# One attention block for prompt and requests, with the modulation products, in a layer on one core

### What is the reference?

```python
mod = jnp.einsum('bd,de->be', jax.nn.silu(c), P['w_ada']) + P['b_ada']
...
    if past is not None:                      # requests: the cache, then the own token
        sel_full = jnp.concatenate([sel_past.astype(q.dtype), sel_new], axis=1)
        win_cat = jnp.concatenate([win_buf.astype(q.dtype), win_new], axis=1)
...
# each branch (compressed blocks of 64, selected, window)
    logits = jnp.einsum('btkgd,bnkd->bkgtn', q, k) * NSA_SCALE + bias
    p = jax.nn.softmax(jnp.where(valid, logits, NEG_INF), axis=-1)
    o = jnp.einsum('bkgtn,bnkd->btkgd', p, v)
...
    gt = jax.nn.sigmoid(gates).reshape(B, T, 3, NSA_KV, NSA_G, 1)
    o = gt[:, :, 0] * o_cmp + gt[:, :, 1] * o_sel + gt[:, :, 2] * o_win
```

### What was edited?

Both attentions and the modulation become one block of 32 unrolled steps. A step takes both branches of one head and one chunk, with one instruction on VectorE for both where there were two, and the logits have two buffers of a step instead of four of a unit; the scores are one step ahead, and the modulation operand has one buffer instead of two. In each half of the steps one branch of the requests is worked off between the prompt's products. Their queries and weights lie in operands filled with zeros, so that the products of all requests and groups add up in one bank: a score product has 512 columns and gives all 64 rows, and a value product has 256 columns for both groups. The keys are turned a group at a time, and keys and values share a ring of four slots.

```diff
-def prompt_attention(nc, io, st):
+def attention(nc, io, st):
...
+    steps = [(g, kv, i) for g in range(G) for kv in range(KV) for i in range(NCH)]
+    N = len(steps)
+    HALF_N = N // 2
...
+        ada = ph.sb("ada", [P, KD, 256])
+        lg = ph.sb("lg", [P, 2, 2, TP])
+        KT = ph.sb("KT", [P, 2, TP])
+        qm = ph.sb("qm", [P, NB * 2 * (NR + G)])
+        PTm = ph.sb("PTm", [P, NPAGE, NB * (NR + H)])
...
+        pV = pL[0:NR, 256:512]
...
+        def slot_of(t):
+            return ring[:, t % 4 // 2, t % 2 * NPAGE:(t % 2 + 1) * NPAGE, :]
+        def arrived(t):
+            return 64 * (t // 4 + 1) if t < 16 else 256 + 16 * ((t - 16) // 4 + 1)
+        def consumed_at(n):
+            br, q = n // HALF_N, n % HALF_N
+            if q < NB:
+                return [16 * br + q]
+            if NB + 3 <= q < NB + 7:
+                return [16 * br + NB + 2 * (q - NB - 3) + k for k in range(2)]
+            return []
...
+            def load_kv(t):
+                br, c, b = t // 16, t // NB % 2, t % NB
+                if t >= 4 and (t - 4) // NB % 2 == 0:
+                    sp.wait_ge(kt_turned, SUB * ((t - 4) // 16) + 2 * ((t - 4) % NB) + 2 + START)
+                elif t >= 4:
+                    sp.wait_ge(used[t % 4], 2 * ((t - 4) // 16) + (t - 4) % NB // 4 + 1 + START)
+                if br == 0:
+                    for n in range(NPAGE):
+                        at = b * NPAGE + n
+                        page = sp.value_load(table[0:1, at:at + 1], min_val=0, max_val=39)
+                        sp.dma_start(slot_of(t)[:, n, :], io["cache_sel_kv"][0, bass.ds(page, 1), :, c].rearrange(
+                            "a t k d -> t (a k d)")).then_inc(kv_in[t % 4], 16)
+                else:
+                    sp.dma_start(slot_of(t), io["cache_win_kv"][0, b:b + 1, :, c].rearrange(
+                        "a (n t) k d -> t (a n) (k d)", n=NPAGE)).then_inc(kv_in[t % 4], 16)
+            def load_modulation(slot):
+                if slot:
+                    sp.wait_ge(ada_done, slot + START)
+                load_ada(sp, io, ada[:], FIRST // 2 + slot, ada_in)
...
+            for n in range(-2, N):
+                if n >= 0 and n % 2 == 0 and n // 2 + 1 < SLOTS:
+                    load_modulation(n // 2 + 1)
+                if n + 2 < N:
+                    for t in consumed_at(n + 2):
+                        load_kv(t)
...
+            def turn_keys(br, j):
+                J, t = SUB * br + j, 16 * br + j // KV
+                if j % KV == 0:
+                    pe.wait_ge(kv_in[t % 4], arrived(t) + START)
+                if J:
+                    pe.wait_ge(kt_kept[(J - 1) % 2], (J - 1) // 2 + 1 + START)
+                for n in range(NPAGE):
+                    last = pe.transpose(pK[:, n * P:(n + 1) * P], slot_of(t)[:, n, j % KV * P:(j % KV + 1) * P], ident)
+                last.then_inc(kt_turned, 1)
+            def request_scores(br, j):
+                J = SUB * br + j
+                if J == 0:
+                    pe.wait_ge(qm_ready, 2 + START)
+                if br and j == 0:
+                    pe.wait_ge(r_out, 1 + START)
+                pe.wait_ge(kt_kept[J % 2], J // 2 + 1 + START)
+                last = pe.matmul(pL[0:NR, :], qm[:, j * NR:(j + 1) * NR], KT[:, J % 2, :], start=(j == 0), stop=(j == SUB - 1))
+                last.then_inc(l_done, 1)
+            def request_turns(br):
+                pe.wait_ge(r_ready2, br + 1 + START)
+                if br == 0:
+                    pe.wait_ge(lq_ready, 1 + START)
+                    pe.transpose(pL[:, 256:256 + NR], lq[:], consts[0:NR, K_ID:K_ID + NR])
+                for n in range(NPAGE):
+                    last = pe.transpose(pL[:, n * NR:(n + 1) * NR], lr[:, n * P:(n + 1) * P], consts[0:NR, K_ID:K_ID + NR])
+                last.then_inc(r_turned, 1)
+            def request_values(br, b):
+                t = 16 * br + NB + b
+                if b == 0:
+                    pe.wait_ge(r_kept, br + 1 + START)
+                    if br == 0:
+                        pe.matmul(pL[0:NR, 0:P], PcT[:], st["vc_s"][:], start=True, stop=True)
+                pe.wait_ge(kv_in[t % 4], arrived(t) + START)
+                for n in range(NPAGE):
+                    last = pe.matmul(pV, PTm[:, n, b * NR:(b + 1) * NR], slot_of(t)[:, n, :],
+                                     start=(b == 0 and n == 0), stop=(b == NB - 1 and n == NPAGE - 1))
+                last.then_inc(used[t % 4], 1)
...
+            scores(0)
+            for n in range(N):
+                br, q = n // HALF_N, n % HALF_N
+                if n and n % NCH == 0:
+                    values(n // NCH - 1)
+                turn(n)
+                if n + 1 < N:
+                    scores(n + 1)
+                if q < NB:
+                    turn_keys(br, 2 * q)
+                if 0 < q <= NB:
+                    request_scores(br, 2 * q - 1)
+                if q == NB + 2:
+                    request_turns(br)
+                if n % 2 == 0:
+                    modulation(n // 2)
+                else:
+                    turn_modulation(n // 2)
+                if q < NB:
+                    turn_keys(br, 2 * q + 1)
+                    request_scores(br, 2 * q)
+                if NB + 3 <= q < NB + 7:
+                    for k in range(2):
+                        request_values(br, 2 * (q - NB - 3) + k)
+                if n < G:
+                    compressed(n)
+            values(N // NCH - 1)
+            pe.wait_ge(r_out, 2 + START)
+            pe.transpose(pK[:, 0:NR], acc[:], consts[0:NR, K_ID:K_ID + NR]).then_inc(out_turned, 1)
...
+            exps(0)
+            scale(0)
+            for n in range(N):
+                br, q = n // HALF_N, n % HALF_N
+                if n + 1 < N:
+                    exps(n + 1)
+                    scale(n + 1)
+                if n % 2 == 0:
+                    keep_modulation(n // 2)
+                if q < NB:
+                    keep_keys(br, 2 * q + 1)
+                if n < G:
+                    a.wait_ge(c_turned, n + 1 + START)
+                    a.activation(pcT[:, n], pCT, ACT.Copy).then_inc(c_kept, 1)
+                if n and n % NCH == 0:
+                    keep_values(n // NCH - 1)
+                if q == NB:
+                    a.wait_ge(r_max, br + 1 + START)
+                    a.activation(lr[:], lr[:], ACT.Exp, bias=mx[:, br:br + 1], accum_out=sx[:, br:br + 1]).then_inc(r_exp, 1)
+            keep_values(N // NCH - 1)
...
+            for k in range(KV):
+                v.tensor_copy(qm[:].rearrange("p (b x) -> p b x", b=NB)[:, :, k * (NR + G):k * (NR + G) + G],
+                              qT[:, k * G:(k + 1) * G, TP:T].rearrange("p h b -> p b h")).then_inc(qm_ready, 1)
...
+            for n in range(N):
+                br, q = n // HALF_N, n % HALF_N
+                keep(n)
+                if n + 1 < N:
+                    logits(n + 1)
+                if q < NB:
+                    keep_keys(br, 2 * q)
+                if n + 1 < N:
+                    factor(n + 1)
+                if n % 2:
+                    modulation(n // 2)
+                if n == 1:
+                    v.wait_ge(lq_exp, 1 + START)
+                    did(v.reciprocal(sx[:, 2:3], sx[:, 2:3]))
+                    v.tensor_scalar(lq[:], lq[:], sx[:, 2:3], gr[:, 0:1], ALU.mult, ALU.mult).then_inc(lq_ready, 1)
+                if q == NB:
+                    request_logits(br)
+                if q == NB + 1:
+                    request_weights(br)
+                if q == NB + 2:
+                    keep_weights(br)
+                if q == NB + 7:
+                    request_out(br)
...
-def request_attention(nc, io, st):
...
-                        prompt_attention(nc, io, st)
-                    request_attention(nc, io, st)
+                        attention(nc, io, st)
```

More of the change, by code:

```diff
@@ L1413, in _ @@
                     v.tensor_copy(st["vc_p"][:], pk[0:16, P:2 * P]).then_inc(outc, 1)
-def prompt_attention(nc, io, st):
-    consts, qT, kvT, obT = st["consts"], st["qT"], st["kvT"], st["obT"]
+def attention(nc, io, st):
+    consts, qT, kvT, obT, ring = st["consts"], st["qT"], st["kvT"], st["obT"], st["ring"]
     ident = consts[:, K_ID:K_ID + P]
-    NU = KV * 2 * NCH
-    RING = 4
+    steps = [(g, kv, i) for g in range(G) for kv in range(KV) for i in range(NCH)]
+    N = len(steps)
+    HALF_N = N // 2
     with Phase(nc, "att") as ph:
-        qs = ph.sb("qs", [P, KV, TP])
-        ada = [ph.sb(f"ada{b}", [P, KD, 256]) for b in range(2)]
+        ada = ph.sb("ada", [P, KD, 256])
         rows = ph.sb("rows", [NMOD, 256])
-        lg = ph.sb("lg", [P, RING, TP])
+        lg = ph.sb("lg", [P, 2, 2, TP])
         PT = ph.sb("PT", [P, 2, NCH, TP])
[L1430 to L1434, removed]
+        nm, sm, rc = (ph.sb(n, [P, 2, 2]) for n in ("nm", "sm", "rc"))
+        lc = ph.sb("lc", [P, G, NCH, KV, NBLK])
```

(262 more changed lines are left out.)

315 lines of the change are left out of this document (41 added, 274 removed).

### What did one profiled run look like?

One profiled execution on the slowest core, in us unless ns is written; L12 is line 12 of the kernel. 1 busy time (PEld: TensorE's weight loads), 2 busy tenths in 40 slices (PEclk: granted clock), 3 DMA queues, 4 the chain that ended last, 5 costly groups with the idle time before them and its releaser, 6 DMA issues. The chain is left out here.

```text
span 2029.3 us, 32107 instructions
## 1 busy us (share of the span) xinstructions
PE 1733.4 (85%) x12112; PEld 1548.5 (76%) x12112; DVE 774.5 (38%) x1481; ACT 552.0 (27%) x881; POOL 164.3 (8%) x184
## 2 busy tenths in 40 slices
PE   4898988988989899766588887888988699997996
PEld 2698888888888798656544443887988599997996
DVE  1254554455455213232254444233343633332223
ACT  2342333333233212100033332002122334432222
POOL 0012222131132101000000000000000000000000
PEclk9799999999898879867888888558999799998997
DMA  6322211221221143444531121652221233332221
GB/s 201 90 63 84 62 52 52 70 65 31 83 72 42 37 136 112 141 141 136 146 104 62 62 79 34 198 166 104 84 83 63 64 102 83 90 97 88 76 84 42
DMA packets 228637, 181.63 MB, mean 89 GB/s; under 512 B 8544, under 2 KB 221017, under 8 KB 228370
## 3 DMA queue, kind: packets, MB, share of 16 engines
q1 hardware_dynamic: 194558, 153.43, 25.1%
q10 hardware_dynamic: 34016, 27.36, 4.4%
HBM read 166.31 MB, written 23.02 MB: 93 GB/s over the span
## 5 line engine op out<-in xcount | busy, mean ns | idle before, releaser
L704 PE MATMUL dn_pg<-proj_xh,dn_wh 128*128 128x260 f32 x832 | 184.4, 298 | 6.9 <-DVE dn_wl L1003 6.9
L704 PE MATMUL dn_pg<-proj_xh,dn_wl 128*128 128x260 f32 x832 | 182.8, 296 | 0.0
L704 PE MATMUL dn_pg<-proj_xl,dn_wh 128*128 128x260 f32 x832 | 179.6, 294 | 0.0
L251 PE MATMUL gu_ps<-fh_xh,gu_wh 128*128 128x260 f32 x704 | 143.0, 284 | 19.1 <-DVE gu_wl L310 19.1
L251 PE MATMUL gu_ps<-fh_xh,gu_wl 128*128 128x260 f32 x704 | 142.9, 285 | 0.0
L251 PE MATMUL gu_ps<-fh_xl,gu_wh 128*128 128x260 f32 x704 | 142.7, 284 | 0.0
L704 PEld LDWEIGHTS dn_pg<-proj_xh,dn_wh 128*128 128x128 f32 x832 | 134.5, 195 | 9.1 <-DVE dn_wl L1003 8.4
L704 PEld LDWEIGHTS dn_pg<-proj_xh,dn_wl 128*128 128x128 f32 x832 | 134.3, 195 | 0.0
L704 PEld LDWEIGHTS dn_pg<-proj_xl,dn_wh 128*128 128x128 f32 x832 | 134.3, 195 | 0.0
L251 PEld LDWEIGHTS gu_ps<-fh_xh,gu_wh 128*128 128x128 f32 x704 | 109.7, 191 | 19.5 <-issue 19.5
L251 PEld LDWEIGHTS gu_ps<-fh_xh,gu_wl 128*128 128x128 f32 x704 | 109.5, 190 | 0.0
(11 more groups left out here) (472 smaller groups left out, 3516.2 us busy)
## 6 DMA issues: line engine op xcount, KB each, us to landing
all_ring<-in_w_gu SPq DMA_DIRECT2D x44, 512.0 KB, 5.0
all_ring<-in_w_in SPq DMA_DIRECT2D x32, 512.0 KB, 6.9
att_ada<-in_w_ada SPq DMA_DIRECT2D x16, 1024.0 KB, 5.3
fd_ring<-in_w_down SPq DMA_DIRECT2D x8, 1408.0 KB, 6.4
all_ring<-in_w_in SPq DMA_DIRECT2D x10, 1024.0 KB, 5.6
fr_ada<-in_w_ada SPq DMA_DIRECT2D x8, 1024.0 KB, 8.7
dn_xs<-in_w_in SPq DMA_DIRECT2D x16, 512.0 KB, 3.7
all_ring<-in_cmp_w ACTq DMA_DIRECT2D x16, 512.0 KB, 4.1
```

The source lines that it names most:

```text
L251: last = pe.matmul(self.ps[:, j, c, 0:HALF], w[:, j, k, :], x[:, k0 + k, c * HALF:(c + 1) * HALF], start=(k0 + k == 0 and w is self.wh and ...
L704: last = pe.matmul(pg[:, j, c, 0:HALF], w[:, j, k, :], x[:, k, c * HALF:(c + 1) * HALF], start=(k == 0 and term == 0), stop=(k == KD - 1 a ...
```

### How long did it take before?

| what | us |
|---|---|
| median of 3 runs | 2037.92 |
| the runs | 2026.79 to 2038.52 |
| the profiled execution's own time | 2030.68 |
| its span | 2029.3 |
| TensorE busy (PE) | 1733.4 |
| weight loads (PEld) | 1548.5 |
| VectorE busy (DVE) | 774.5 |
| ScalarE busy (ACT) | 552.0 |

### What happened to the run time?

Faster: a run takes 4.2% less time than it did.

The changed kernel takes 1948.07 us (median of 4 runs, 1944.88 to 1952.78) against 2033.6 us for the kernel before, run beside it: a ratio of 0.9584, with a 95% interval of 0.9544 to 0.9623, or 85.5 us less. The profiled execution has a span of 1946.1 us. The last product before the attention ends at 1017.2 (1011.4 before), and the first product of the mix stands at 1326.94 (1410.46 before). So this stretch takes 309.8 us where it took 399.1: 89.3 us less. What comes before it was 5.8 us longer in this execution, and what follows is as long as it was (618.8 and 619.1).

What follows compares the result with a forecast made beforehand. Steps were bound by TensorE (floor near 9.5 us) or their chain (about 8), so some 9.8 us each: 314 us plus 12 of prologue and end, 326 against 389. Gaining about 63 us gives 1970 us, range 1930 to 2005.

Steps and rivals of the forecast that it cites:

- the sum: TensorE's work in the new block: about 202 + 30 + 34 + 34 + 5 = 305 us.
- The chain of a step: Turn, copy, logits, exponential, factor, scale, turn in each prompt step, one step ahead: 7.5 us, about 8 with handoffs.
- handoffs: Passing work between engines in a step's chain: raises its 7.5 us to about 8 us.
- The key turns: TensorE's turning of the requests' keys, said to stay at 29.7 us in the new block.
- a better clock: A granted TensorE clock above the 0.62 of the old requests' stage, which may add some gain; no size given.
- the block 326 with its ends: The new attention block: 314 us of steps and 12 us of prologue and end, against 389 to the last request product.
- part of 12: The block's prologue and end together, put at 12 us.
- wide products: The requests' 64 score records of 512 columns and 128 value records of 256: about 34 us each group.
- The way to the other side: Strongest counter-case: buffers and queues expose the steps' chain, 12.5 us a step, ending about 2050 us; chance of slower 0.03.

### Why was the prediction right?

The forecast was 1970 us with a range of 1930 to 2005; the kernel takes 1948.07, 85.5 us less than before where about 63 were forecast. Direction and mechanism held: the waits that the overlap was to fill went about as forecast, and the excess is in TensorE's busy time, which the sum had too large.

**The main cause is that the requests' products stand in time that the prompt's steps would otherwise wait, at a TensorE that is thereby kept busy and faster.** With the same products in the same new block, but the requests' after the prompt's steps, the kernel took 2034.49 us: all of the gain was gone. The traces split the 89.8 us between the two blocks, which have the same 1174 TensorE records: 57.3 us less idle time, and 32.5 us because the same records are shorter, with a granted clock of 0.92 over the block against 0.85. Of the idle time 38.6 us are the steps' waits for scaled weights (58.5 against 19.9); most of the rest are waits of the requests' part for its own chain and its loads, which show when it stands alone.

From the kernel before to that run without the overlap, the stretch between the work ahead of the attention and the mix stayed as long as it was (399.1 and 399.6 us). TensorE's busy time in it fell from 329.0 to 307.5 us, and its idle time rose from 70.1 to 92.1: the new operands and the longer waits of the new steps cancelled. With the overlap it is 275.0 busy and 34.8 idle. The time at the lower level of the clock went from 163 us to 120 without the overlap and 50 with it.

Point by point:

- *The chain of a step was put at about 8 us: 7.5 of VectorE, ScalarE and turns, and a little for handoffs.* The length is right. With the prompt's steps alone, a step took 262.0 / 32 = 8.2 us, and TensorE waited 58.5 us for scaled weights. In the common block that wait is 19.9 us. But the three terms were only (95.6 + 80.9 + 31.4) / 32 = 6.5 us with the steps alone, so by this account handoffs were 1.7 us a step and not 0.5; that the two errors cancelled was luck. The new prompt steps are worse alone than the old stage (281.2 us with the prologue, against 247.6). No run shows why; in the code, the scores are one step ahead, where they were two units ahead with four logit buffers.
- *TensorE was to hold about 305 us of work, where the two stages had 328.* Too much: the block has 275.0 us busy. Up to the last request product the forecast saved about 23 us of busy time and 40 of waits; measured were 54.0 (329.0 to 275.0) and 35.8 (62.6 to 26.8). The sum took the prompt's products over at their old length. With no change of form the scores cover 44.9 us for 54.3 and the value products 36.6 for 42.2, with shorter records; the turns cover 26.1 for 32.2, as more of them follow each other. The key turns were carried over at 29.7 us and take 20.6. For the records that got shorter, the clock is the difference that the traces show: 0.90 and 0.62 in the old stages, 0.95 in the steps now. The prediction had said only that a better clock "may add some".
- *A step was to take 9.8 us, the block 326 with its ends.* It took 8.8, and 301.8 to the last step's end. The prologue was 18.8 us instead of part of 12, so the steps gave more than the whole.
- *The requests' wide products were priced at 34 us each.* Right: 34.3 for scores, 30.9 for values. But what they replace was read wrongly. The 53.1 us of narrow scores looked like a cost of their form. With narrow scores put back into the common block they took 32.6 us; eight narrow records last 0.95 us where two wide ones last 1.07. Their old price was that of a stage granted 0.62. What the form does change is the clock: in the first eight steps, with TensorE as busy as with wide scores, the granted clock was 0.84 with narrow ones against 1.00. The kernel with narrow scores took 1960.82 us, 0.9648 of the kernel before where the changed one takes 0.9584, so most of the gain doesn't need wide scores. How the remaining 12.7 us divide between the lower clock and the additional copy and turn of the scores is open: wide scores with that copy and turn took 1950.94, a ratio of 0.9612, too near to either. Narrow value products weren't put back.
- *The way to the other side, 12.5 us a step from a single modulation buffer, four key slots and in-order queues, did not come.* TensorE has no wait for a transfer in the new steps. Loads run at 119 GB/s there, against 69 and 132 in the two old stages.

In this block the clock and the idle time weren't to be had one by one: with the order of the work alone changed, both moved. The Trainium skill, page "TensorE: Matmul & The Clock Gate", section "Part 1: The HAM clock gate", says that TensorE's clock is gated by how busy the engine has lately been, between 1.2 and 2.4 GHz. The traces agree only in part. The prompt's steps alone, with 58.5 us of waits for scaled weights, had 0.85, and the filled ones, with 19.9, had 0.95. But with narrow scores TensorE was busy for 276.7 of 303.0 us of steps and was granted 0.86, where in the changed kernel it was busy for the same 91% (257.8 of 283.0) and was granted 0.95. So filling gaps isn't enough: what they are filled with counted too.

### What carries over to other kernels?

When two stages each leave TensorE waiting, put the products of one into the chain of the other, and price the result by the products at the upper level of the clock, not by their rows from a stage with a low one. A row's length depends on the clock of the place where it stood as well as on its form: before changing a form because it looks dear, read the granted clock beside it. Then see whether the clock comes with the form: the narrow scores were as short as the wide ones at the upper level, but with them the clock fell, at the same busy share. And a block that is worse alone (281.2 us for 247.6) can still be the better host, if what it waits for is filled.

### What was not expected of the hardware?

A busy TensorE can stay at the lower level of its clock. In the requests' stage before it worked without a gap from 1275.8 to 1293.5 (busy 17.69 of 17.70 us), on turns of keys and narrow scores, and was granted 0.50 throughout. The same turns with wide scores, behind the prompt's steps, were granted 1.00, with TensorE busy for 25.4 of 28.6 us.

At the upper level eight narrow records, with 4 columns each, took 0.95 us, and the eight loads of their 128 columns of weights covered 0.97 us beside them; two wide ones, with 512 columns each and 64 of weights, took 1.07. The Trainium skill, page "TensorE: Matmul & The Clock Gate", section "LDWEIGHTS (loading the stationary operand)", says that a load's time goes by its columns, not by the rows. The traces agree in direction, though not in proportion, with 134 ns for 64 columns and 192 ns for 128.
